# Sums of squares of two group norms: from GpSimd pairs plus TensorE to TensorE alone

## The diff under test

The pair sums on GpSimd are dropped at both junctions. TensorE multiplies each of the eight squares by the column of ones, 24 one-column products a group in place of 12, and waits for ScalarE's squares directly; the columns to be added on VectorE are 3 x 8 in place of 3 x 4.

```diff
-        self.sums = k.ps[sums_bank][:, 0:3 * DT // 2].rearrange("p (j i) -> p j i", j=3)
+        self.sums = k.ps[sums_bank][:, 0:3 * DT].rearrange("p (j i) -> p j i", j=3)
...
-        self.pool_s = Steps(k, name + "_pairs", [(g, i) for g in groups for i in range(DT // 2)])
...
-    def pairs(self, pool, g):
-        for i in range(DT // 2):
-            self.act_s.wait(pool, ("sq", g, 2 * i + 1))
-            self.pool_s.done(self.k.nc.gpsimd.tensor_tensor(self.slots[2 * i], self.slots[2 * i], self.slots[2 * i + 1],
-                                                            ALU.add), (g, i))
-
     def add_up(self, pe, g):
         if g:
             self.dve_s.wait(pe, ("sum", g - 1))
-        for i in range(DT // 2):
-            self.pool_s.wait(pe, (g, i))
+        for i in range(DT):
+            self.act_s.wait(pe, ("sq", g, i))
             for j, at in enumerate(SUB):
-                ins = self.k.nc.tensor.matmul(self.sums[:, j, i:i + 1], self.slots[2 * i][:, at:at + P],
+                ins = self.k.nc.tensor.matmul(self.sums[:, j, i:i + 1], self.slots[i][:, at:at + P],
                                               self.k.ones[:, 0:1], start=True, stop=True)
         self.pe_s.done(ins, ("sums", g))
...
                 mid.add_some(pool, g)
-                mid.next.pairs(pool, g - 1)
-            mid.next.pairs(pool, NT - 1)
...
                     join.add_some(pool, g)
-                    join.next.pairs(pool, g - 1)
-            join.next.pairs(pool, NT - 1)
```

## The computation

```python
def rmsnorm(x, g):
    xf = x.astype(jnp.float32)
    xf = xf * lax.rsqrt(jnp.mean(xf * xf, axis=-1, keepdims=True) + RMS_EPS)
    return (xf * g.astype(jnp.float32)).astype(x.dtype)

def swiglu_half(x, pre, post, w_gate, w_up, w_down):
    h = rmsnorm(x, pre)
    y = (jax.nn.silu(h @ w_gate) * (h @ w_up)) @ w_down
    return x + 0.5 * rmsnorm(y, post)

...
    h = swiglu_half(x, W['ffn1_pre'], ...)
    u = rmsnorm(h, W['mix_pre'])
    p = u @ W['w_in']
...
    h = h + rmsnorm(merged @ W['w_out'], W['mix_post'])
    y = swiglu_half(h, W['ffn2_pre'], ...)
```

## The kernel as it stood

| | |
|---|---|
| median of three runs | 3370.88 us (3370.1 to 3381.6) |
| profiled execution | 3375.33 us, span 3373.7 us |
| TensorE busy | 3185.4 us, 94% |
| VectorE busy | 1635.6 us, 48% |
| ScalarE busy | 945.9 us, 28% |
| GpSimd busy | 298.3 us, 9% |
| mean granted TensorE clock | 0.968 |

### Its profile

One profiled execution on the slowest core, in us unless ns is written; L12 is line 12 of the kernel. 1 busy time (PEld: TensorE's weight loads), 2 busy tenths in 40 slices (PEclk: granted clock), 3 DMA queues, 4 the chain that ended last, 5 costly groups with the idle time before them and its releaser, 6 DMA issues. The chain is left out here.

```text
span 3373.7 us, 61706 instructions
## 1 busy us (share of the span) xinstructions
PE 3185.4 (94%) x25432; PEld 2952.6 (88%) x25432; DVE 1635.6 (48%) x2868; ACT 945.9 (28%) x1696; POOL 298.3 (9%) x330
## 2 busy tenths in 40 slices
PE   7999999999999999969898979999997999999997
PEld 7999999998899899828676568888797999999997
DVE  4454455446545555566543533222226454444545
ACT  5212221224112222254554341212134221222112
POOL 0000000004001122240003000000014000000003
PEclk8999999999999999979998989999998999999999
DMA  6111111103422120001005641111033111111112
GB/s 187 42 39 61 37 50 37 57 22 110 148 75 70 45 77 4 17 25 44 28 26 172 219 141 47 45 39 47 25 101 113 51 37 45 54 38 49 37 34 92
DMA packets 259808, 218.28 MB, mean 65 GB/s; under 512 B 44050, under 2 KB 237371, under 8 KB 258996
## 3 DMA queue, kind: packets, MB, share of 16 engines
q1 hardware_dynamic: 254772, 196.34, 18.9%
q0 software_dynamic: 3824, 19.47, 1.7%
q10 hardware_dynamic: 1040, 0.00, 0.0%
HBM read 179.81 MB, written 35.96 MB: 64 GB/s over the span
## 5 line engine op out<-in xcount | busy, mean ns | idle before, releaser
L1452 PE MATMUL banks<-XR,wR 128*128 128x344 f32 x6336 | 1007.7, 321 | 12.6 <-DVE XR L1828 7.8
L1452 PEld LDWEIGHTS banks<-XR,wR 128*128 128x128 f32 x6336 | 1002.3, 189 | 13.4 <-issue 10.0
L1452 PE MATMUL banks<-hidR,wR 128*128 128x344 f32 x3168 | 511.0, 321 | 2.9 <-DVE tiles L1677 2.9
L1452 PEld LDWEIGHTS banks<-hidR,wR 128*128 128x128 f32 x3168 | 500.5, 188 | 9.2 <-DVE tiles L1677 4.5
L1063 PE MATMUL banks<-XR,gateR 128*128 128x344 f32 x2304 | 398.2, 330 | 15.0 <-DVE gateR L2938 8.2
L1063 PEld LDWEIGHTS banks<-XR,gateR 128*128 128x128 f32 x2304 | 371.2, 190 | 30.3 <-issue 8.6
L1063 PE MATMUL banks<-XR,pR 128*128 128x344 f32 (+1 forms) x1944 | 319.3, 325 | 3.6 <-DVE pR L2163 2.9
L1063 PEld LDWEIGHTS banks<-XR,pR 128*128 128x128 f32 (+1 forms) x1944 | 312.6, 191 | 10.3 <-issue 6.1
L1580 DVE TENSOR_TENSOR tiles<-tiles,banks 128x344 f32<-128x344 f32 x480 | 240.4, 511 | 166.0 <-PE banks L1452 165.1
L1535 ACT ACTIVATE sq<-sq 128x344 f32<-128x344 f32 x120 | 59.2, 494 | 904.6 <-DVE sq L1560 904.6
L1560 DVE TENSOR_TENSOR sq<-banks,shared 128x344 f32<-128x344 f32 x120 | 61.9, 516 | 374.8 <-PE banks L1452 374.8
(11 more groups left out here) (434 smaller groups left out, 3498.2 us busy)
## 6 DMA issues: line engine op xcount, KB each, us to landing
wraw<-in_ffn_down SPq DMA_DIRECT2D x22, 1024.0 KB, 4.9
wraw<-in_ffn_gate SPq DMA_DIRECT2D x43, 512.0 KB, 3.7
wraw<-in_ffn_up SPq DMA_DIRECT2D x43, 512.0 KB, 4.8
praw<-in_w_in SPq DMA_DIRECT2D x26, 512.0 KB, 4.3
tiles<-h_spill SPq DMA_DIRECT2D x9, 1376.0 KB, 6.8
tiles<-in_cache_mla SPq DMA_DIRECT2D x64, 144.0 KB, 2.9
tiles<-in_cache_mla POOLq DMA_DIRECT2D x64, 144.0 KB, 3.0
h_spill<-tiles SPq DMA_DIRECT2D x6, 1376.0 KB, 6.5
```

What stands on the lines that cost most here:

```text
L1452: ins = self.k.nc.tensor.matmul(out, wgt[:, a, cols], x(b)[:, grp(g)], start=first and n == 0, stop=last and n == 2)
```

## A guess before measuring

The prediction took TensorE to bound both places where the change acts. Added products 17 us, plus 6 for the clock, minus 6 given back, made 17 us on 3370.9: 3388 us, range 3379 to 3398.

## Timing with the edit

Change in run time: +0.35%.

Over 13 runs each, the kernel took 3387.77 us after the change (3383.33 to 3402.72) and 3375.63 us before it (3370.10 to 3381.82): ratio 1.0035, 95% interval 1.0026 to 1.0044, that is 8.8 to 14.9 us more. The change makes the kernel slower by about a third of a per cent.

What follows compares the result with a forecast made beforehand.

Steps and rivals of the forecast that it cites:

- The added products take 2.9 us per group at full clock: Both junctions, TensorE: doubling a group's twelve one-column products adds 2.9 us per group, 17 us over six groups.
- The clock falls under longer thin products: Mostly ahead of the second FFN: group 2 nearer 5 us than 2.9, some later products 1 to 1.5 us more; 5 to 8 us.
- VectorE's low parts fall from 6.61 to 4.64 us: Both junctions: about 2 us back in each place, about 2 us more where added products fill TensorE's idle time; 6 us.
- The mixer gives 9 us, the second FFN 8: Split of the 17 us slowdown: mixer norm some 9 us, the second FFN's norm some 8.
- The total rises by those 17 us: Whole kernel: 17 us more on 3370.9, slower by about half a per cent.
- 3388 us: Whole kernel's predicted time after the change, range 3379 to 3398 us.
- The larger chance, 0.51: Whole kernel: chance 0.51 of slower by over 0.5%, against 0.46 within 0.5% and 0.03 faster by over 0.5%.
- The rival: Both stages: clock stays up, faster VectorE shortens the waits in full; not slower, about 3377 us; no chance of its own.

## Afterwards

### Why the prediction was right in direction and in the two stages, and some 5 us too high in the total

The main cause of the measured slowdown is the products added to TensorE. Each group's sums stand in TensorE's queue between products that everything waits for. From their first product to their last they became longer by 2.7 to 3.5 us in five groups and by 5.1 us in the sixth, 20.3 us in all. With the products added and GpSimd's pairs kept the kernel took 3395.65 us, 21.4 us more than the kernel before beside it; with the pairs dropped and no product added, so that half of the squares is left out of the sums, it took 3368.59 us, 5.7 us less.

Below, the mixer stage and the FFN stage run at the two junctions from VectorE's first low part of group 1 to the copy of group 2's factor. The scan is the run of 7192 small products of TensorE behind the mixer's projection, which the change does not touch.

- *The added products take 2.9 us per group at full clock, 17 us for six.* Right, a little high. A group's 24 records, two for each product, ran for 2.74 us before (the two rows added up to 2.88 us overlap), and the 48 of the mixer's last group, where the clock held, for 5.42 us.
- *The clock falls under longer thin products: group 2 ahead of the second FFN costs nearer 5 us, some products behind longer sums 1 to 1.5 us more, 5 to 8 us in all.* Right in kind, near in size. That group's sums took 10.40 us instead of 5.26, at a granted clock of 0.50; 24 wide products behind longer sums lost 1.1, 1.5 and 2.3 us. TensorE's busy time in the two stages rose by 24.4 us; less six times 2.7 us, that leaves some 8 us for the clock, an estimate from these rows.
- *VectorE's low parts fall from 6.61 to 4.64 us, 2 us come back in each place, and 2 us more where the added products fill idle time.* Right in the waits: TensorE's idle time fell by 2.7 us in the mixer stage (5.70 to 2.98) and by 4.2 us in the FFN stage (7.13 to 2.91). The waits behind the low parts went from 4.14 to 2.17 and from 2.93 to 0.93 us, and the next waits, 0.76 and 1.88 us, were filled by the longer sums. Ahead of the FFN the shorter wait was worth more than its 2 us, because the clock stayed up behind it: 24 products took 4.05 instead of 5.58 us. At the mixer the same 2 us bring nothing by themselves in the one trace that can show it: with the pairs dropped and no product added the stage took 38.5 us (37.1 to 38.6 in the four kernels with the old norm there), as TensorE spent them in its next wait for VectorE, 2.29 us instead of 0.76.
- *The mixer gives 9 us, the second FFN 8, 17 in all.* The two stages grew by 10.5 and 7.0 us, 17.5. This sum was right for the stages, though a single profile holds a stage only to some 3 us.
- *The total rises by those 17 us.* This step failed: it rose by 12.1 us (8.8 to 14.9). The sum took every stage that the change does not touch to stay as it was. The products of the scan took 246.3 instead of 250.3 us. The start of the kernel was 2.0 us shorter too, but it varies by that much from trace to trace. With the mixer alone changed, the scan's products took 244.3 us, and the kernel grew by 5.0 us (2.0 to 8.4) although the mixer stage grew by 13.7 us in the execution profiled. With 36 unneeded small products put into an idle stretch of TensorE just ahead of the scan, and the norms as before, the scan's products took 245.3 us and the kernel 1.0 to 7.1 us less. With everything from the scan on only delayed by 15.5 us, they took 248.1 us. So what was given back comes with instructions added to TensorE ahead of the scan, needed or not, and not with the norm.
- *3388 us.* The measured median is 3387.77 us, but that closeness is partly luck: the three runs of before known then had a median of 3370.88 us, thirteen have 3375.63. The rise was forecast as 17 us and was 12. The larger chance, 0.51, stood on slower by over 0.5%; the measured 0.35% lies within 0.5%, which had 0.46.
- *The rival: the clock stays up and both waits shorten in full, so that it is not slower, at about 3377 us.* (That figure is itself 6 us above the 3370.9 us of the sum.) The waits shortened, but the clock did not stay up: the granted clock fell from 0.90 to 0.78 in the mixer stage and from 0.79 to 0.74 in the FFN stage.

What stays open: why that place of the code is better, and how it goes on with other shifts; two shifts were tried, and both helped alike. The Trainium skill, page "Runtime: NRT & Kernel Launch", section "Instruction fetch mechanics", says that an engine's sequencer fetches its instructions block by block through a DMA queue of its own, and that the cost of crossing a block's boundary is "mostly hidden". The trace agrees with "mostly": of 56 instruction packets during the scan's products before, 8 were followed by unexplained idle time over 0.15 us, 0.24 to 1.20 us each. In the four kernels with TensorE's instructions of the scan in their old place there are 7 to 10 such stretches, four of them at the same places of the scan, and in the four with them moved 0 to 2. That a late block is what TensorE waits for there is argued from this, and was not shown by itself; and of the 4.1 us that the scan gave back only 2.0 were idle time of TensorE, the other 2.1 show as shorter busy time.

### What to carry to other kernels

Work moved from a side engine to the engine that bounds the kernel was paid in full here, and as it consisted of thin products it took the clock down for itself and for what followed: price such work at both clock levels, by rows. A wait that gets shorter need not be a gain if the next wait on the same queue is for the same engine; walk on to the next one, with the work as it will stand there, before counting it. And expect a few microseconds of change in long unrolled stages behind an edit that adds or removes instructions: a difference of a tenth of a per cent is not yet the edit's own merit.

### What was not expected of the hardware

- Adding 36 unneeded small products to TensorE's program ahead of a long unrolled scan made the scan 5.0 us shorter in the profile (250.3 to 245.3) and the kernel 0.12% faster (0.03 to 0.21%).
- A stage whose code is the same took 42.2 us in one profile and 45.4 in another, by where TensorE's clock fell: 48 records of one-column products took 5.9 us in one and 7.6 us in the other.
- VectorE's eight low parts of a group (344 columns each) took 6.6 us where GpSimd's pair sums ran beside them and 4.64 us where only one GpSimd addition of the residual did (groups 1 and 2, every trace here).
